# Delta-rule layers: the first keys' convolution, silu and squares ahead of the decay table, and the first head's gate projection beside the first inverse

## The chip, the cores and the metric

The kernel runs on one core of one Trainium2 chip. The metric is the device time of one execution in microseconds (us). TensorE multiplies matrices, VectorE, ScalarE and GpSimd (POOL in the rows) work elementwise, and SyncE (SP) issues the DMAs. Each engine works through its own instructions in the order in which they are written, and semaphores tie the engines together.

## What is computed

The reference is a backbone of four layers over 256 context and 512 latent tokens with 1024 features. Layers 0 and 3 are gated delta-rule mixers, layer 1 a linear recurrence, layer 2 windowed attention. The change touches the delta-rule layers alone. What they compute, cut to the core:

```python
p = h @ w_in
qkv = silu(centred_dwconv(p[..., :CONV_DIM], conv_w))     # width 4, per channel
z = p[..., CONV_DIM:CONV_DIM + VAL_DIM]                    # gate path
q, k = l2norm(q) * 128 ** -0.5, l2norm(k)                  # 8 heads of 128
beta = sigmoid(b);  g = -exp(a_log) * softplus(a + dt_bias)   # per head and direction
gc = cumsum(g per chunk);  decay = exp(gc_i - gc_j) below the diagonal
t_mat = eye + strict(beta k k^T * decay)                   # one triangular system per chunk
sol = triangular_solve(t_mat, [v * beta, k * beta * exp(gc)])
# scan over the chunks, forward and backward in time:
#   v_new = u - w S;  o = q S + (q k^T * decay) v_new;  S = S * d + k^T v_new
out = (rmsnorm(o_forward + o_backward) * silu(z)) @ w_out
```

## The kernel before

One delta-rule layer is `gdn_phase`. It handles the 16 value heads one after the other; two value heads share one query-key head. The 768 tokens are six chunks of 128, and both directions (d = 0 and 1) go side by side. The work is laid out in slots numbered n = -2 to 16, each with 19 positions p. In slot n the scan of head n runs, beside it the inverse of the triangular matrices of head n + 1 (`levels`, positions 2 to 18: seven doubling levels, then three steps of refinement), and in between TensorE is given filling work by a table, `fill_plan`. Its entries are:

- X0, X1: projection of a tile of keys (even n) or queries (odd n) for the first 256 and the other 512 tokens; V0, V1: of a head's values; Z0, Z1: of its gate;
- x0, x1: sums of squares for the norm of keys or queries; G0, G1: Gram matrices (keys with keys, or with queries); k0, k1 and t0, t1: transposes of keys and values; o0, o1: sums for the output's norm.

Entries alternate between two PSUM banks, and an entry waits until ScalarE's `keep` has copied the entry before it out of its bank. Each ScalarE `keep` stands in the position where its entry ends.

Slot -2 is the **table slot**: no inverse and no scan run in it. It computes the decay table of all heads: the projection of the 64 rows a and b (`project`, L476), then softplus and running sums along the tokens (VectorE L1258 to L1273, ScalarE L1066 and L1068), which SyncE writes to DRAM and reads back broadcast over the partitions (L819 to L820, L800). GpSimd adds a mask to what came back (`capped`, L1431), and ScalarE turns it into decay factors (`decay`, L1161). Beside it the slot makes the first keys ready: convolution (`conv`, VectorE L1297 and L1300), silu (`silu_x`, ScalarE L1188), squares (GpSimd L1462), sums x0 and x1 (TensorE L900), logarithm and exponential (ScalarE L1127, L1132), the multiplication (VectorE L1416), Gram matrices G0 and G1 (TensorE L907), their copy (L1118), a mask (VectorE L1400), the product with the decay factors (`matrix`, L1342) and its bfloat16 copy (L1139), with which the first inverse starts (TensorE L938, position 2 of slot -1).

Slot -1 projects the first queries (X0, X1) beside the first inverse. Their weights are loaded by SyncE (`load_x`, L790); in SyncE's order that load stands behind the reload of the next head's sums (`load_g`, L800), and that one waits until `capped(0)` is done.

Several ScalarE functions live in different tables: a program places an ACT_TABLE_LOAD ahead of a function whose table isn't in, and the kernel asks for the one that has both logarithm and exponential (`preload_act_table_set`) at certain points.

In layer 3 the context's output isn't wanted: there Z0 and the context part of the queries fall away, and slot -1 has X1 alone.

Of the kernel before, what the change touches and what calls it, by code (L numbers as in the profile page):

```python
# [26 lines left out]
ALU = mybir.AluOpType  # L27
# [7 lines left out]
T = CTX + SEQ  # L35
# [454 lines left out]
CONVW = T + 2  # L490
# [50 lines left out]
AFTER = {"x": 12, "G": 15, "k": 15, "t": POS - 2}  # L541
FIRST = {"X0": 0, "X1": 1, "V0": 2, "V1": 4, "Z0": 6, "Z1": 8, "x0": 12, "x1": 12, "G0": 16, "G1": 16}
SPLIT = {2: (8,), 4: (5, 6, 8), 6: (4, 5, 6, 7, 8)}
# [3 lines left out]
def fill_plan(last):  # L547
# [7 lines left out]
    for n in range(-2, GU + 1):  # L555
        unit, tile = 0 <= n + 1 < GU, n < 2 * GH - 2
# [17 lines left out]
        if n == -2:  # L574
            order = ["X0", "X1", "V0", "V1"] + ["Z0"] * (not last) + ["Z1", "x0", "x1"]
        for use in order:
# [40 lines left out]
def gdn_phase(env, l, j):  # L617
# [11 lines left out]
    last = l == DEPTH - 1  # L629
# [131 lines left out]
    def vz(n):  # L761

        return -2 if n == -1 else n

    def q_from(n):
        return CTX if last and n % 2 else 0
# [17 lines left out]
    def sync(sp):  # L784
# [38 lines left out]
        for n in SLOTS:  # L823
            m = n + 1
# [17 lines left out]
            if 0 <= m and m + 1 < GU:  # L842
                sp.wait_ge(ad.sem, ad.at(vz(n), "V1"))
                load_v(m + 1)
                sp.wait_ge(ad.sem, ad.at(vz(n), "Z1"))
                load_z(m + 1)
# [210 lines left out]
    def scalar(act):  # L1057
# [6 lines left out]
        def soft():  # L1064
            act.wait_ge(t_dve.sem, t_dve.at("abs"))
            act.activation(R1, R1, ACT.Exp, scale=-1.0).then_inc(*t_act.up("e1"))  # L1066
            act.wait_ge(t_act.sem, t_act.at("e1"))
            act.activation(R1, R1, ACT.Ln, bias=env.epsc[:, 3:4]).then_inc(*t_act.up("l1"))  # L1068
# [133 lines left out]
        for p in range(2):  # L1202
            for use in done[-2, p]:
                keep(-2, use)
        soft()
        for n in SLOTS:
            m = n + 1
            for p in range(POS):
# [12 lines left out]
                if n in U and p % 3 == 1 and p <= 16:  # L1221
                    values(n, p // 3)
                if p == 9 and n in TILES:
                    silu_x(n)
# [8 lines left out]
    def vector(dve):  # L1233
# [19 lines left out]
        dve.tensor_copy(hot[:, 0], env.ident[:, P - 1:P].broadcast_to([P, P])).then_inc(*t_set.up("hot0"))  # L1253
        dve.tensor_copy(hot[:, 1], env.ident[:, 0:1].broadcast_to([P, P])).then_inc(*t_set.up("hot1"))
        dve.wait_ge(t_mm.sem, t_mm.at("rows"))
        dve.wait_ge(t_ld.sem, t_ld.at("al1"))
# [32 lines left out]
        dve.wait_ge(t_dve.sem, t_dve.at("neg"))  # L1289

        convt = env.vec[:, 2 + j, :].rearrange("p (w t) -> p w t", w=4)

        def conv(i, tile, sig, key, lo):
            col = lambda w: convt[:, w, tile:tile + 1]
            acc, pad = v.acc[:, i], v.pad[:, i]
            lo = lo + 2 if lo else 0
            dve.tensor_scalar(acc[:, lo:CONVW], pad[:, lo:CONVW], col(0), None, ALU.mult).then_inc(*sig.up(key, 0))  # L1297
            for w in range(1, 4):
                dve.wait_ge(sig.sem, sig.at(key, w - 1))
                dve.scalar_tensor_tensor(acc[:, lo:CONVW], pad[:, lo + w:w + CONVW], col(w), acc[:, lo:CONVW],  # L1300
                                         ALU.mult, ALU.add).then_inc(*sig.up(key, w))

# [74 lines left out]
        def finish(m):  # L1377

            ot = v.OT[:, m % 2, LO:T]
            dve.wait_ge(ors.sem, ors.at(m))  # L1380
            dve.scalar_tensor_tensor(ot, ot, env.vec[:, 1, GN_ROW + j:GN_ROW + j + 1], v.sq[:, LO:T],
                                     ALU.mult, ALU.mult).then_inc(*og.up(m, 0))
            dve.wait_ge(og.sem, og.at(m, 0))
            dve.wait_ge(aev.sem, aev.at(vz(m - 1), "Z1"))
            dve.tensor_tensor(ot, ot, v.sz[:, m % 2, LO:T], ALU.mult).then_inc(*og.up(m, 1))

        for n in SLOTS:
            m = n + 1
            for p in range(POS):
# [8 lines left out]
                if p == 17 and n % 2 == 0 and n + 2 in U:  # L1398
                    dve.wait_ge(aev.sem, aev.at(n, "G1"))
                    dve.tensor_tensor(v.KK, v.KK, v.offneg.unsqueeze(1).broadcast_to([P, NT, P]), ALU.mult).then_inc(*kkn.up(n // 2 + 1))  # L1400
                if p == 7 and n in TILES:
                    h = (n + 2) // 2
                    dve.wait_ge(aev.sem, aev.at(n, "X1"))
                    dve.wait_ge(sx.sem, sx.at(n - 1, 1))
                    conv(0, h + (8 if n % 2 == 0 else 0), convx, n, q_from(n))
                if p == 9 and n - 1 in U:
# [13 lines left out]
    def gpsimd(pool):  # L1420
        pool.wait_ge(t_set.sem, t_set.at("hot1"))
        pool.wait_ge(t_dve.sem, t_dve.at("neg"))
        idb = env.ident.unsqueeze(1).broadcast_to([P, NT, P])
# [9 lines left out]
        def ones_on_diagonal(m):  # L1433
# [4 lines left out]
            for d in BOTH:  # L1438
                pool.wait_ge(m1.sem, m1.at(m - 1, d))
                pool.tensor_copy(MTb[d], idb).then_inc(*minit.up(m, d, "t"))  # L1440

        capped(0)
        ones_on_diagonal(0)
        for n in SLOTS:
# [10 lines left out]
            if n + 3 in U:  # L1455
                capped(n + 3)
            if n in TILES:
                t = v.k if n % 2 == 0 else v.q
                pool.wait_ge(sx.sem, sx.at(n, 1))
                pool.wait_ge(og.sem, og.at(n - 1, 0))  # L1460
                lo = q_from(n)
                pool.tensor_tensor(v.sq[:, lo:T], t[:, lo:T], t[:, lo:T], ALU.mult).then_inc(*sqx.up(n))  # L1462
            if m in U:
# [1063 lines left out]
```

## Time and profile before

| what | value |
|---|---|
| median of three runs | 3291.44 us (3290.88 to 3293.27) |
| the profiled execution, its own time | 3295.26 us |
| its span, first to last instruction | 3293.5 us |
| TensorE matmuls busy | 3108.8 us, 94% |
| VectorE busy | 1745.3 us, 53% |
| ScalarE busy | 1522.9 us, 46% |
| GpSimd busy | 775.7 us, 24% |
| mean granted TensorE clock | 0.976 |

The profile is one execution. A row of the timeline has the start in us from the start of the span, the length, the engine, the line of the kernel, the operation with its tiles, the shape and how many instructions were merged into the row; in brackets stands how long the engine had been idle before it and what ended that. A merged row carries the shape of its first instruction. Every float32 matmul leaves two records.

### The profile page before, as it was taken

Reading aid. Unit: us, or ns where it says so; the run is one execution under the profiler, and the core shown is the slowest. Engines: PE = TensorE matmul, PEld = TensorE weight load, DVE = VectorE, ACT = ScalarE, POOL = GpSimd, SP = SyncE. Lnnn points to the kernel's source line nnn. Section 1 sums busy time; section 2 is a strip of 40 time slices with the busy share of each in tenths; the row PEclk is TensorE's granted clock in tenths of the full one; section 3 lists DMA queues with packets and bytes.
Section 4 is the critical chain, followed back from the end, with each engine's and each line's share of the span. In section 5 each row is a group of like instructions: output and inputs, shape, how many; then the busy total and the mean of one; then the engine's idle time right before and its main releaser. Section 6 shows DMA issues by size and latency. Waiting matters only on the chain. (4 is left out here: it accounts for less than half of the span.)

```text
span 3293.5 us, 56323 instructions
## 1 busy us (share of the span) xinstructions
PE 3108.8 (94%) x22057; PEld 2038.3 (62%) x22057; DVE 1745.3 (53%) x3545; ACT 1522.9 (46%) x3283; POOL 775.7 (24%) x588
## 2 busy tenths in 40 slices
PE   5878999999999999999999999796999999999998
PEld 2346777777777764455545565443777777777753
DVE  1136666666666652244442344344667767766632
ACT  3135555555555541145532444333556555555521
POOL 0033433333343220001101011003343434343300
PEclk9689999999999999999999999998999999999999
DMA  9911211221121027012302111202122212121135
GB/s 375 321 56 44 70 51 56 60 60 56 48 73 56 29 70 264 3 53 63 132 18 49 33 46 41 82 11 72 49 62 64 64 52 72 52 75 53 43 118 191
DMA packets 224099, 261.97 MB, mean 80 GB/s; under 512 B 19418, under 2 KB 158948, under 8 KB 223716
## 3 DMA queue, kind: packets, MB, share of 16 engines
q1 hardware_dynamic: 223844, 258.46, 24.6%
q8 instruction: 174, 2.85, 0.4%
q14 instruction: 81, 0.66, 0.1%
HBM read 239.15 MB, written 19.27 MB: 78 GB/s over the span
## 5 line engine op out<-in xcount | busy, mean ns | idle before, releaser
L894 PE MATMUL ps<-hT,W 128*128 128x512 f32 (+1 forms) x2656 | 997.4, 506 | 3.2 <-DVEq L192 2.0
L894 PEld LDWEIGHTS ps<-hT,W 128*128 128x128 f32 x2656 | 470.4, 192 | 200.8 <-issue 171.6
L1319 DVE CAST_PREDICATED arena<-mask,ps 128x384 bf16<-128x384 uint32 x448 | 252.6, 564 | 201.7 <-PE ps L963 166.2
L1144 ACT CAST arena<-ps 128x384 bf16<-128x384 f32 x384 | 167.0, 482 | 339.0 <-PE ps L950 338.0
L2355 PE MATMUL ps<-arena 128*128 128x512 f32 x712 | 309.5, 592 | 2.6 <-SPq L192 2.4
L1321 DVE CAST_PREDICATED arena<-mask,ps 128x384 bf16<-128x384 uint32 x448 | 250.2, 558 | 0.0
L2355 PEld LDWEIGHTS ps<-arena 128*128 128x128 f32 x712 | 133.9, 190 | 166.4 <-issue 161.7
L1990 PE MATMUL ps<-hT,W 128*128 128x512 f32 (+1 forms) x608 | 218.2, 493 | 0.8 <-DMA W<-in_att_w_in 0.5
L1431 POOL TENSOR_TENSOR arena<-arena,cst 128x768 f32<-128x768 f32 x64 | 117.1, 1852 | 386.6 <-DVE arena L1288 384.0
L1300 DVE SCALAR_TENSOR_TENSOR arena<-arena,vec 128x770 f32<-128x770 f32 (+1 forms) x192 | 196.2, 1022 | 6.8
L961 PEld LDWEIGHTS ps<-arena 128*128 128x128 bf16 x2304 | 153.1, 98 | 42.4 <-issue 32.5
L963 PEld LDWEIGHTS ps<-arena 128*128 128x128 bf16 x2304 | 146.2, 99 | 53.1 <-issue 48.7
L1358 DVE SCALAR_TENSOR_TENSOR arena<-ps,arena 128x128 f32<-128x128 f32 x320 | 96.8, 343 | 145.5 <-PE ps L1008 145.0
L961 PE MATMUL ps<-arena 128*128 128x64 bf16 x2304 | 165.0, 194 | 5.3 <-ACT arena L1144 5.3
L963 PE MATMUL ps<-arena 128*128 128x64 bf16 x2304 | 164.9, 194 | 0.0
L1365 DVE SCALAR_TENSOR_TENSOR arena<-arena,ps 128x128 f32<-128x128 f32 x256 | 86.3, 342 | 142.7 <-PE ps L1031 113.3
L950 PEld LDWEIGHTS ps<-arena 128*128 128x128 bf16 x2304 | 96.6, 98 | 102.9 <-issue 59.1
L1170 ACT ACTIVATE arena<-ps,arena 128x128 f32<-128x128 f32 x320 | 117.9, 378 | 87.2 <-PE ps L1016 87.1
L1468 POOL TENSOR_TENSOR W<-W,arena 128x768 f32<-128x768 f32 (+1 forms) x64 | 97.4, 1543 | 238.0 <-DVE arena L1416 238.0
L2169 DVE TENSOR_REDUCE arena<-ps 128x1 f32<-128x256 f32 (+2 forms) x96 | 61.6, 641 | 161.9 <-PE ps L2029 100.7
L1990 PEld LDWEIGHTS ps<-hT,W 128*128 128x128 f32 x608 | 107.3, 190 | 63.6 <-issue 52.3
L1462 POOL TENSOR_TENSOR arena<-arena 128x768 f32<-128x768 f32 (+1 forms) x32 | 44.2, 1381 | 432.3 <-ACT arena L1188 432.3
(279 smaller groups left out, 6112.5 us busy)
## 6 DMA issues: line engine op xcount, KB each, us to landing
arena<-in_ada_w SPq DMA_DIRECT2D x24, 2048.0 KB, 19.5
W<-in_gdn_w_in SPq DMA_DIRECT2D x95, 512.0 KB, 4.0
arena<-decay_sums SPq DMA_DIRECT2D x64, 384.0 KB, 4.1
W<-decay_rows SPq DMA_DIRECT2D x64, 384.0 KB, 5.1
arena<-in_gdn_w_out SPq DMA_DIRECT2D x32, 512.0 KB, 10.6
W<-in_gdn_w_out SPq DMA_DIRECT2D x30, 512.0 KB, 3.5
arena<-gated SPq DMA_DIRECT2D x32, 384.0 KB, 8.0
gated<-arena SPq DMA_DIRECT2D x24, 384.0 KB, 2.3
```

The costliest lines, as they stand in the source:

```text
L894: mm = pe.matmul(ps[:, b, 0:t1 - t0], w[:, i, :], env.hT[:, i, t0:t1], start=(i == 0), stop=(i == KD - 1))
L961: pe.matmul(ps[:, 2 * d + 1, c * 64:(c + 1) * 64].rearrange("p (b s) -> p b s", s=s), MTb[d][:, c], xcol[:, c], start=True, stop=True)
L963: mm = pe.matmul(ps[:, 2 * d, c * 64:(c + 1) * 64].rearrange("p (b s) -> p b s", s=s), Xb[d][:, c], tcol[:, c], start=True, stop=True)
L1144: act.copy(half_cols(Xb[d], s, d), ps[:, 2 * d, 0:384].rearrange("p (c b s) -> p c b s", c=NT, s=s)).then_inc(*inxe.up(m, lv, d))
L1170: act.activation(v.VK[:, d], ps[:, 4 + d, P:2 * P], ACT.Copy, scale=sc_col(KDEC, c, m, d)).then_inc(*rve.up(m, s, d, "k"))
L1300: dve.scalar_tensor_tensor(acc[:, lo:CONVW], pad[:, lo + w:w + CONVW], col(w), acc[:, lo:CONVW], ALU.mult, ALU.add).then_inc(*sig.up(key, w))
L1319: dve.copy_predicated(half_cols(Mb[d], s, d), wide(env.m4[:, d, lv]), src_m).then_inc(*inm.up(m, lv, d, "m"))
L1321: dve.copy_predicated(half_cols(MTb[d], s, 1 - d), wide(env.m4[:, 1 - d, lv]), src_t).then_inc(*inm.up(m, lv, d, "t"))
L1431: pool.tensor_tensor(g, g, cap, ALU.add).then_inc(*gcap.up(m, d))
L1468: pool.tensor_tensor(qd, qd, v.q[:, LO:T], ALU.mult).then_inc(*qdd.up(m, d))
L1990: mm = pe.matmul(ps[:, b, 0:t1 - t0], w[:, i, :], env.hT[:, i, t0:t1], start=(i == 0), stop=(i == KD - 1))
L2355: return pe.matmul(ps[:, bank(n) + i, :], g_at(k)[:, t * P:(t + 1) * P], w_at(k)[:, i * 512:(i + 1) * 512], start=(k == first), stop=(k == ...
```

## The change

Within each delta-rule layer:

- VectorE runs the convolution of the first keys (slot -2) ahead of the decay table's steps, not behind them; ScalarE runs its silu ahead of the table's softplus; GpSimd squares it ahead of `capped(0)`, and its wait for the end of the table ("neg") moves behind these.
- In the table slot TensorE gets V0 and V1 together at position 2, x0 and x1 at position 5, G0 and G1 at position 7.
- Z0 and Z1 of the first head leave the table slot and are filled into slot -1, beside the first inverse, behind the queries' projection.
- Two waits that were for Z1 of slot -2 are now for Z1 of slot -1: the load of head 1's gate weights and the first head's last multiplication.

```diff
-FIRST = {"X0": 0, "X1": 1, "V0": 2, "V1": 4, "Z0": 6, "Z1": 8, "x0": 12, "x1": 12, "G0": 16, "G1": 16}
+FIRST = {"X0": 0, "X1": 1, "V0": 2, "V1": 2, "x0": 5, "x1": 5, "G0": 7, "G1": 7}
...
         if n == -2:
-            order = ["X0", "X1", "V0", "V1"] + ["Z0"] * (not last) + ["Z1", "x0", "x1"]
+            order = ["X0", "X1", "V0", "V1", "x0", "x1"]
+        if n == -1:
+            order += ["Z0"] * (not last) + ["Z1"]
...
-                sp.wait_ge(ad.sem, ad.at(vz(n), "Z1"))
+                sp.wait_ge(ad.sem, ad.at(n, "Z1"))
...
+        silu_x(-2)
         soft()
...
-                if p == 9 and n in TILES:
+                if p == 9 and n in TILES and n > -2:
                     silu_x(n)
...
+        dve.wait_ge(t_set.sem, t_set.at("pad"))
+        conv_x(-2)
         dve.wait_ge(t_mm.sem, t_mm.at("rows"))
...
-            dve.wait_ge(aev.sem, aev.at(vz(m - 1), "Z1"))
+            dve.wait_ge(aev.sem, aev.at(m - 1, "Z1"))
...
-                if p == 7 and n in TILES:
-                    h = (n + 2) // 2
-                    dve.wait_ge(aev.sem, aev.at(n, "X1"))
-                    dve.wait_ge(sx.sem, sx.at(n - 1, 1))
-                    conv(0, h + (8 if n % 2 == 0 else 0), convx, n, q_from(n))
+                if p == 7 and n in TILES and n > -2:
+                    conv_x(n)
...
     def gpsimd(pool):
-        pool.wait_ge(t_set.sem, t_set.at("hot1"))
-        pool.wait_ge(t_dve.sem, t_dve.at("neg"))
...
+        squares(-2)
         capped(0)
+        pool.wait_ge(t_set.sem, t_set.at("hot1"))
+        pool.wait_ge(t_dve.sem, t_dve.at("neg"))
         ones_on_diagonal(0)
```

`conv_x` and `squares` hold the lines that stood in the loops before; `squares` is the same wait and multiplication, made a function. Lines of the changed kernel are 2 to 23 higher from L579 on.

The orders below are those of layer 0. TensorE in the table slot, before (L894 is a projection, L476 the rows a and b, L867 and L873 the table's transposes and totals, L900 x0 and x1, L907 G0 and G1):

```order
L476 MATMUL ps<-hT,W 128x512 x8
L894 MATMUL ps<-hT,W 128x256 x8
L867 MATMUL ps<-cst,arena 128x128 x6
L894 MATMUL ps<-hT,W 128x512 x8
L873 MATMUL ps<-arena 128x96 x2
L894 MATMUL ps<-hT,W 128x256 x8
L894 MATMUL ps<-hT,W 128x512 x8
L900 MATMUL ps<-arena,cst 128x256
L900 MATMUL ps<-arena,cst 128x512
L907 MATMUL ps<-arena 128x128 x6
```

and after (L896, L869, L875, L902, L909 are the same operations):

```order
L476 MATMUL ps<-hT,W 128x512 x8
L896 MATMUL ps<-hT,W 128x256 x8
L896 MATMUL ps<-hT,W 128x512 x8
L869 MATMUL ps<-cst,arena 128x128 x6
L875 MATMUL ps<-arena 128x96 x2
L902 MATMUL ps<-arena,cst 128x256
L902 MATMUL ps<-arena,cst 128x512
L909 MATMUL ps<-arena 128x128 x6
```

The gate's two projections are gone from the slot, and V1 stands ahead of the table's transposes.

ScalarE at the front of the table slot, after (L1103 copies X1 out, L1190 is the silu, L1068 and L1070 the softplus, L1076 the exponential of the sums, L1107 the values' copies); before, the rows from L1103 to L1107 had no ACT_TABLE_LOAD among them and the silu stood behind the gate's:

```order
L1103 COPY arena<-ps 128x512
L1190 ACT_TABLE_LOAD
L1190 ACTIVATE arena<-arena 128x256
L1190 ACTIVATE arena<-arena 128x512
L1068 ACT_TABLE_LOAD
L1068 ACTIVATE arena<-arena 128x768
L1070 ACT_TABLE_LOAD
L1070 ACTIVATE arena<-arena,epsc 128x768
L1076 ACT_TABLE_LOAD
L1076 ACTIVATE arena<-arena 64x768
L1107 COPY arena<-ps 128x256
```

Four table loads have come in, one of them between the two functions of the softplus.

ScalarE in slot -1 from the queries' silu (L1190) on, after; L1110 is the gate's silu, L1146 the casts of the inverse's levels, L1200 the values' silu, L1129 and L1134 logarithm and exponential of x0 and x1, L1150 the cast of the first refinement step:

```order
L1190 ACTIVATE arena<-arena 128x512
L1194 ACT_TABLE_LOAD
L1110 ACT_TABLE_LOAD
L1110 ACTIVATE arena<-ps 128x256
L1113 ACT_TABLE_LOAD
L1146 CAST arena<-ps 128x12x32 x2
L1146 CAST arena<-ps 128x6x64 x2
L1200 ACT_TABLE_LOAD
L1110 ACTIVATE arena<-ps 128x512
L1129 ACT_TABLE_LOAD
L1150 CAST arena<-ps 128x768 x2
L1134 ACT_TABLE_LOAD
```

Before, L1192 (now L1194) was followed directly by the casts, and logarithm and exponential stood between the two pairs of casts without a load of their own. On TensorE x1 and one product of G0 now stand between the first refinement step (L975, L976) and the second (L983, L984), and the rest of G0, G1, k0 and k1 behind the second; before, x0 and x1 stood ahead of level 6 and all of G and k between the two steps.

## Rows read from the trace of the kernel before

**Rows 1.** Busy time by stretch: us, engines busy (instructions), PEclk granted clock, DMA share.
```profile
225.70:275.50 49.80, 37.04 (x399) 27.78 (x399) 31.54 (x47) 26.59 (x51) 21.44 (x16) 0.83 0.19 49
2281.10:2326.20 45.10, 33.33 (x376) 24.69 (x376) 30.14 (x47) 24.75 (x48) 19.32 (x16) 0.75 0.21 54
...
232.00:243.00 11.00, 9.83 (x106) 5.20 (x103) 5.97 (x12) 6.29 (x18) 8.95 (x6) 1.00 0.01 1
243.00:256.00 13.00, 5.47 (x98) 4.67 (x96) 10.77 (x15) 5.91 (x9) 2.13 (x1) 0.73 0.47 122
```
**Rows 2.** Timeline of TensorE, layer 0, from the table to the first inverse.
```profile
189.46 1.54 PE L867 MATMUL ps<-cst,arena 128*128 128x128 f32 x6 [6.61 <-DVE arena L1273]
...
199.85 10.51 PE L894 MATMUL ps<-hT,W 128*128 128x256 f32 x32
217.08 2.90 PE L900 MATMUL ps<-arena,cst 128*128 128x256 f32 x4 [6.71 <-POOL arena L1462]
222.71 2.90 PE L907 MATMUL ps<-arena 128*128 128x128 f32 x12 [2.74 <-DVE arena L1416]
225.70 5.92 PE L894 MATMUL ps<-hT,W 128*128 128x256 f32 x18
231.46 0.34 PE L938 MATMUL ps<-identb,arena 128*128 128x64 bf16 x6
```
**Rows 3.** Timeline of VectorE, layer 0: table, convolution, and a later convolution.
```profile
179.45 1.26 DVE L1258 TENSOR_SCALAR arena<-ps,stat 128x256 f32<-128x256 f32 x2 [16.61 <-PE ps L476]
...
202.13 6.43 DVE L1300 SCALAR_TENSOR_TENSOR arena<-arena,vec 128x770 f32<-128x770 f32 x3
...
258.20 3.13 DVE L1300 SCALAR_TENSOR_TENSOR arena<-arena,vec 128x770 f32<-128x770 f32 x3
```
**Rows 4.** Timeline of ScalarE, layer 0, table slot: softplus and decay factors.
```profile
182.61 0.93 ACT L1068 ACTIVATE arena<-arena,epsc 128x768 f32<-128x768 f32 x1
...
221.48 3.60 ACT L1161 ACTIVATE arena<-arena 128x128 f32<-128x128 f32 x12
```
**Rows 5.** Timeline of SyncE and of GpSimd, layer 0: sums, queries' weights, mask.
```profile
192.88 0.82 SPq L800 DMA_DIRECT2D arena<-decay_sums  x2
...
207.12 0.43 SPq L790 DMA_DIRECT2D W<-in_gdn_w_in  x1
...
201.68 4.57 POOL L1431 TENSOR_TENSOR arena<-arena,cst 128x768 f32<-128x768 f32 x2 [201.23 <-DVE arena L1288]
211.95 3.56 POOL L1431 TENSOR_TENSOR arena<-arena,cst 128x768 f32<-128x768 f32 x2 [1.15 <-DMA arena<-decay_sums]
```
**Rows 6.** DMA issues, layer 0 (KB, median us to landing): sums; queries' weights; whole run.
```profile
arena<-decay_sums SPq DMA_DIRECT2D x2, 384.0 KB, 3.9
...
W<-in_gdn_w_in SPq DMA_DIRECT2D x1, 512.0 KB, 6.6
...
W<-in_gdn_w_in SPq DMA_DIRECT2D x95, 512.0 KB, 4.0
```
**Rows 7.** Timeline of slot -1, layer 0: ScalarE, then TensorE.
```profile
252.77 1.28 ACT L1192 ACT_TABLE_LOAD   x1
254.07 0.86 ACT L1144 CAST arena<-ps 128x384 bf16<-128x384 f32 x2
...
267.55 1.56 PE L907 MATMUL ps<-arena 128*128 128x128 f32 x12
269.00 1.21 PE L909 MATMUL ps<-cst,arena 128*128 128x128 f32 x6
272.86 0.49 PE L990 MATMUL ps<-arena 128*128 128x128 bf16 x6 [1.30 <-DVE arena L1330]
```
**Rows 8.** Layer 3: SyncE, the landing of the queries' weights, TensorE.
```profile
2262.24 0.43 SPq L790 DMA_DIRECT2D W<-in_gdn_w_in  x1
...
W<-in_gdn_w_in SPq DMA_DIRECT2D x1, 512.0 KB, 6.8
...
2281.15 5.60 PE L894 MATMUL ps<-hT,W 128*128 128x512 f32 x10
```

More of the change, by code:

```diff
@@ L1254, in vector, with conv, conv_x @@
         dve.tensor_copy(hot[:, 1], env.ident[:, 0:1].broadcast_to([P, P])).then_inc(*t_set.up("hot1"))
+        convt = env.vec[:, 2 + j, :].rearrange("p (w t) -> p w t", w=4)
+        def conv(i, tile, sig, key, lo):
+            col = lambda w: convt[:, w, tile:tile + 1]
+            acc, pad = v.acc[:, i], v.pad[:, i]
+            lo = lo + 2 if lo else 0
+            dve.tensor_scalar(acc[:, lo:CONVW], pad[:, lo:CONVW], col(0), None, ALU.mult).then_inc(*sig.up(key, 0))
+            for w in range(1, 4):
+                dve.wait_ge(sig.sem, sig.at(key, w - 1))
+                dve.scalar_tensor_tensor(acc[:, lo:CONVW], pad[:, lo + w:w + CONVW], col(w), acc[:, lo:CONVW],
+                                         ALU.mult, ALU.add).then_inc(*sig.up(key, w))
+        def conv_x(n):
+            dve.wait_ge(aev.sem, aev.at(n, "X1"))
+            dve.wait_ge(sx.sem, sx.at(n - 1, 1))
+            conv(0, (n + 2) // 2 + (8 if n % 2 == 0 else 0), convx, n, q_from(n))
+        dve.wait_ge(t_set.sem, t_set.at("pad"))
+        conv_x(-2)
         dve.wait_ge(t_mm.sem, t_mm.at("rows"))
@@ L1289, in vector @@
         dve.wait_ge(t_dve.sem, t_dve.at("neg"))
[L1291 to L1301, printed above, removed]
         def levels(m, p):
@@ L1440, in ones_on_diagonal, with squares @@
                 pool.tensor_copy(MTb[d], idb).then_inc(*minit.up(m, d, "t"))
+        def squares(n):
+            t = v.k if n % 2 == 0 else v.q
+            pool.wait_ge(sx.sem, sx.at(n, 1))
+            pool.wait_ge(og.sem, og.at(n - 1, 0))
+            lo = q_from(n)
+            pool.tensor_tensor(v.sq[:, lo:T], t[:, lo:T], t[:, lo:T], ALU.mult).then_inc(*sqx.up(n))
+        squares(-2)
         capped(0)
+        pool.wait_ge(t_set.sem, t_set.at("hot1"))
+        pool.wait_ge(t_dve.sem, t_dve.at("neg"))
         ones_on_diagonal(0)
@@ L1456, in gpsimd @@
                 capped(n + 3)
[L1457 to L1462, printed above, removed]
+            if n in TILES and n > -2:
+                squares(n)
             if m in U:
```

## Prediction

> **What bounds the kernel now.** I read the stretches first, then the timeline of each engine through the table slot of layer 0, then the same in layer 3. Over the whole run TensorE is busy nearly always, but in the two places of this change it isn't: the slot of the first inverse takes 49.8 us in layer 0 and 45.1 in layer 3, with TensorE busy 37.0 and 33.3 of it [rows 1], and the table slot has three holes [rows 2]. TensorE waits 6.61 us for the table's last copy (189.46), runs the gate's Z0 and Z1 for 10.51 us from 199.85, waits 6.71 us for the squares of the first keys (217.08), then 2.74 us for their norm (222.71). At 225.70 the queries' projection starts, and at 231.46 the first inverse. So the end of the table slot hangs on the first keys: their convolution comes only after the table (202.13) and takes 6.43 us for three steps beside GpSimd's mask, where a later one takes 3.13 [rows 3]. What the change can win is the time from the table to 225.70.
>
> **What is moved to the front.** Before the table VectorE is idle for 16.61 us until 179.45, waiting for the rows a and b [rows 3]. One step at about 0.6 and three in 3.13 us put the convolution into that hole, some 3.8 us; it costs nothing there. The silu and the squares follow on ScalarE and GpSimd, which have nothing else to do at that time: GpSimd's first work of the layer is the mask at 201.68, after 201 us of idling [rows 5]. If that cover were gone, the convolution would delay the table by its 3.8 us.
>
> Not free is one table load. Silu throws out the table that holds logarithm and exponential together, so a load of 1.28 us (the length of a load in [rows 7]) now stands between the two functions of the softplus, at 182.61 [rows 4], on the chain that makes the sums. The load ahead of the first of them and the one ahead of the next exponential fall into waits. The sums come 1.28 us later in each layer.
>
> **What is next late.** Without the gate and with the keys ready, TensorE has x0, x1, G0 and G1 behind the table's totals. V1 runs ahead of the table's transposes, in the 6.61 us hole. The transposes start at about 190.8, copies and totals bring x0 to about 194, and from x0's start to G1's end it was 217.08 to 225.61, 8.5 us [rows 2]. With 1 us for the table's last steps, which now stand between, G1 ends at about 203.7. The inverse's input needed the stretch from G1's end to 231.46 at most, 5.85 us; the 3.60 us of decay factors [rows 4], which ran beside x and G before, now come in behind G1. That gives 213.2 at the latest.
>
> But the queries' projection must come first, and its weights are late. Their load was issued at 207.12, 0.87 us after the mask of head 0 ended (201.68 + 4.57) [rows 5], because SyncE has it behind the reload that waits for the mask. The mask is no longer held up by the end of the table, only by the sums: issued at 192.88 + 1.28 = 194.16, the second 0.4 later, landed after 3.9 [rows 6], so about 198.5. The mask itself takes 3.56 us alone and 4.57 beside the convolution [rows 5]; VectorE now has one multiplication beside it, and I take 4.1, nearer to the middle. So 202.6, the load at 203.5, only 3.6 us earlier than before. It landed after 6.6 us, together with the same two neighbours as it will have now, against 4.0 in the median of all such loads [rows 6]; I take 6.6 and arrive at 210.1. The projection starts there, not at 225.70: 15.6 us won. The first inverse follows 5.8 us later as before (231.46 - 225.70), at about 216, so the 213.2 above is covered.
>
> In layer 3 the same chain holds. The load at 2262.24 also moves 3.6 us forward, lands after 6.8, at about 2265.4, and TensorE began its projection there at 2281.15 [rows 8]: 15.7 us. Since TensorE has then been idle for some 5 us, more of this projection may run at 1.2 GHz than before, where G0 and G1 ran directly ahead of it (222.71, 225.70). Bounds are 0 and 2.9 us a layer, half of the 5.8; I take 0.6. The table slots together save 31.3 - 1.2 = about 30 us.
>
> **What the slot of the first inverse pays.** Z0 and Z1 are 10.5 us of matmuls in layer 0 and, with 512 of 768 tokens, 7.0 in layer 3. They are dealt out one to four at a time between the levels. From 243 to 256 TensorE was busy 5.47 of 13 us [rows 1], waiting for VectorE's convolution and ScalarE's tables, so most of them fit. A group of them stretches a level by up to 1.7 us, and the granted clock pays part back: it was 0.73 in that stretch, a mix of 2.4 and 1.2 GHz, and 1.00 from 232 to 243, where TensorE was busy 9.83 of 11 us.
>
> ScalarE gets two table loads and a silu for Z0 ahead of the casts at 254.07 [rows 7], about 2.9 us more, of which the earlier copy of X1 (the projection is packed a little closer) gives back 1.5. At the end of the slot x1, its logarithm, a new load of 1.28, the exponential and the multiplication all stand between the first refinement step and the second. From x0's start to G0 that chain took 5.6 us for both (217.08 to 222.71); for x1 alone some 4.2, with the load 5.5, with VectorE's next subtraction 6.3. Before, G and k filled 267.55 to 270.21, 2.7 us, in that place. So 3.6 more; the warmer clock in the step ahead gives back about 1.5. G and k then stand before the third step, where TensorE idled 1.30 (272.86), and their copies hold up ScalarE's last casts by about 1. Sum for layer 0: +3, from 0 (all in idle time) to +7.
>
> In layer 3 x1 stays at position 12, but Z1's silu and x1's logarithm and exponential bring three loads, 3.8 us, into the chain of casts; about half was idle time. I take +2, from 0 to +4.
>
> A page speaks against all of these loads. The Trainium skill (ScalarE: Activation LUTs, What ACT_TABLE_LOAD costs) gives a switch 1283 ns for the load and about 1380 for a drain, 2.66 us in all. Here the cast at 254.07 starts 0.02 us after the load's end [rows 7], so the trace shows the load without that drain. By the page's figure each load on the path would cost 1.4 us more; see the rival below.
>
> **Sum.** -30 + 3 + 2 = -25 us. Against the profiled execution (span 3293.5, itself 3295.26) that is 3270; the median of the runs lies 3.8 lower, and 3291.4 - 25 = 3266.5.
>
> **Rivals.**
> *The weights land sooner.* If the queries' load takes the 4.0 us of the median instead of 6.6 and 6.8, the projection starts 2.7 us earlier in each layer: 3261. Against it: the reload ahead and the rows behind it are the same transfers.
> *The gate's work lies on the path after all.* TensorE takes its instructions in order, and each group of Z could hold up the level behind it by its full length: 10.5 + 7.0 instead of 5: 3279. For it: the levels wait in turn for all three engines. Against it: TensorE's 12.8 and 11.8 us of idle time in these slots [rows 1].
> *Loads drain.* One load a layer on the sums' chain and about three in slot -1, eight in all at 1.4 more: 3277. The gap of 0.02 us speaks against it.
> *Slower: the clock stays at 1.2 GHz through the first inverse.* TensorE's 37.0 us at a mean clock of 0.83 are 30.7 at 2.4 GHz, with the gate 41.2, at 1.2 GHz 82; that is 33 more than 49.8. In layer 3, 25 + 7 become 64, 19 more than 45.1. Together +52 - 30: 3313. It decides once the two slots together get 30 us longer. For it: TensorE now idles right before the projection. Against it: before, too, it idled there and the clock was full again by 232 [rows 1].
> *The front is not what ends the slot.* If the convolution, silu or squares ran late (a wait I misread), the projection would start where it did: within 0.2% of before.
>
> **How the numbers follow.** Forecast 0.76, weights sooner 0.08, gate on the path 0.08, drains 0.03, clock 0.03, no effect 0.02. The forecast's own terms reach from -33 (slots unchanged, mask 3.56, clock at once) to about -17 (+7, +4, cold projections); both ends at once are unlikely. The range 3256 to 3278 takes in the sooner weights, the drains and nearly the serial gate. A measurement of this kernel can tell about 0.2%, 6.6 us, from no change. Faster 0.95, same 0.02, slower 0.03.
>
> **What would show it.** In the profile after: the convolution's three steps at 3.1 us in all, ending before the table's first step; a table load between the softplus's functions and the sums about 1.3 later; the mask directly behind the sums' landing; the queries' projection waiting for its DMA near 210 and 2265, and not for GpSimd or VectorE; the first inverse starting some 15 us earlier in each layer; its slot 2 to 3 us longer, with x1's exponential in front of the second refinement step. I would be wrong if the projection waited for something else than its weights, if slot -1 grew by more than 7 us, or if what is won came back in a later slot, where head 1's gate weights and queries now come later in SyncE's order.

## The result and the profile after

The changed kernel takes 3272.04 us in the median (3268.95 to 3275.18), beside 3293.27 for the kernel before on the same chip: a ratio of 0.9921, with a 95% interval from 0.9908 to 0.9933. A second comparison, with the experiments, gave 0.9937 (0.9925 to 0.9949). The forecast was 3266.5 with a range from 3256 to 3278: the sign and the range hold, and the gain, 21.2 us in the first comparison and 19.7 in the second, is 4 to 5 us smaller than the 25 forecast.

To read what single stretches won, four lengths are enough, two for each delta-rule layer. **A** runs from the first matmul of the rows a and b (L476) to the first matmul of the first inverse (L938 before, L940 after): the rest of the table slot. **B** runs from there to the first matmul of the second head's inverse: slot -1. The next slot lasted 60.8 us in layer 0 and 56.1 in layer 3 in every kernel of this study, within 0.02 us. From the start of that slot to the start of layer 1 it was 1138.7 us before and 1137.6 in the changed kernel, and in layer 3 to the end of the span 962.4 and 962.6, so what was won did not come back in a later slot.

| kernel | A, layer 0 | B, layer 0 | A, layer 3 | B, layer 3 | sum |
|---|---|---|---|---|---|
| before | 62.53 | 48.89 | 62.24 | 44.51 | 218.17 |
| changed | 48.60 | 52.68 | 47.75 | 46.34 | 195.37 |
| changed, profiled again | 48.76 | 52.64 | 47.86 | 46.33 | 195.59 |

On the page, the busy times over the whole run are now (TensorE had 3108.8 us before):

```profile
PE 3100.7 (95%) x22057; PEld 2030.0 (62%) x22057; DVE 1740.8 (53%) x3545; ACT 1537.7 (47%) x3296; POOL 773.4 (24%) x588
```

TensorE's timeline after, in layer 0 from the table's transposes to the first inverse and then the same end in layer 3 (L869 and L875 are the table's, L902 x0 and x1, L909 G0 and G1, L896 a projection). These rows answer to [rows 2, 8]:

```profile
188.63 0.88 PE L869 MATMUL ps<-cst,arena 128*128 128x128 f32 x6 [1.02 <-DVE arena L1296]
190.69 0.69 PE L875 MATMUL ps<-arena 128*128 128x96 f32 x4 [1.18 <-DVE arena L1300]
191.21 1.48 PE L902 MATMUL ps<-arena,cst 128*128 128x256 f32 x4
196.32 2.25 PE L909 MATMUL ps<-arena 128*128 128x128 f32 x12 [3.63 <-DVE arena L1424]
208.01 7.56 PE L896 MATMUL ps<-hT,W 128*128 128x256 f32 x18 [9.44 <-DMA W<-in_gdn_w_in]
215.41 0.34 PE L940 MATMUL ps<-identb,arena 128*128 128x64 bf16 x6
...
2258.06 6.54 PE L896 MATMUL ps<-hT,W 128*128 128x512 f32 x10 [8.96 <-DMA W<-in_gdn_w_in]
2264.43 0.34 PE L940 MATMUL ps<-identb,arena 128*128 128x64 bf16 x6
```

Of the three holes of [rows 2], that of 6.61 us is down to 1.02, that of 6.71 is gone, and that of 2.74 is now 3.63. Behind them stands one long wait of 9.44 us, and it is for a DMA: the queries' weights. VectorE's, ScalarE's, GpSimd's and SyncE's rows show how it came about; they answer to [rows 3 to 5]:

```profile
167.68 0.62 DVE L1264 TENSOR_SCALAR arena<-arena,vec 128x770 f32<-128x770 f32 x1 [8.33 <-issue]
168.34 3.14 DVE L1267 SCALAR_TENSOR_TENSOR arena<-arena,vec 128x770 f32<-128x770 f32 x3
177.33 1.26 DVE L1281 TENSOR_SCALAR arena<-ps,stat 128x256 f32<-128x256 f32 x2 [5.85 <-PE ps L476]
...
179.62 0.84 ACT L1068 ACTIVATE arena<-arena 128x768 f32<-128x768 f32 x1 [5.87 <-DVE arena L1283]
180.48 1.28 ACT L1070 ACT_TABLE_LOAD   x1
181.78 0.93 ACT L1070 ACTIVATE arena<-arena,epsc 128x768 f32<-128x768 f32 x1
...
196.79 3.57 POOL L1437 TENSOR_TENSOR arena<-arena,cst 128x768 f32<-128x768 f32 x2 [22.75 <-DMA arena<-decay_sums]
...
201.24 0.43 SPq L792 DMA_DIRECT2D W<-in_gdn_w_in  x1
```

The convolution (L1264, L1267) ends at 171.5, ahead of the table's first step at 177.33. A table load of 1.28 us stands between the softplus's two functions. The mask (L1437) follows the sums' landing and takes 3.57 us, and the queries' load (L792) is issued behind it, at 201.24. All of this is what the prediction listed as the signs of its being right.

### The profile page after: what moved, and what is told of

Same layout as the page of the kernel before. It is cut to its first block and busy times, and to the rows that moved or that the text cites. A ratio compares the mean times of both kernels' runs of the same rounds, so it can differ in the third digit from the quotient of the medians.

```text
span 3273.4 us, 56337 instructions
## 1 busy us (share of the span) xinstructions
PE 3100.7 (95%) x22057; PEld 2030.0 (62%) x22057; DVE 1740.8 (53%) x3545; ACT 1537.7 (47%) x3296; POOL 773.4 (24%) x588
## 5 line engine op out<-in xcount | busy, mean ns | idle before, releaser
L896 PE MATMUL ps<-hT,W 128*128 128x512 f32 (+1 forms) x2656 | 1000.6, 506 | 21.4 <-DMA W<-in_gdn_w_in 18.4
L896 PEld LDWEIGHTS ps<-hT,W 128*128 128x128 f32 x2656 | 470.6, 193 | 214.8 <-issue 184.6
L1146 ACT CAST arena<-ps 128x384 bf16<-128x384 f32 x384 | 166.9, 482 | 348.4 <-PE ps L952 347.2
L1267 DVE SCALAR_TENSOR_TENSOR arena<-arena,vec 128x770 f32<-128x770 f32 (+1 forms) x192 | 189.7, 988 | 6.8
L1466 POOL TENSOR_TENSOR arena<-arena 128x768 f32<-128x768 f32 x64 | 117.0, 1828 | 65.2 <-ACT arena L1141 65.2
```

The source lines that it names most:

```text
L896: mm = pe.matmul(ps[:, b, 0:t1 - t0], w[:, i, :], env.hT[:, i, t0:t1], start=(i == 0), stop=(i == KD - 1))
L1146: act.copy(half_cols(Xb[d], s, d), ps[:, 2 * d, 0:384].rearrange("p (c b s) -> p c b s", c=NT, s=s)).then_inc(*inxe.up(m, lv, d))
L1466: pool.tensor_tensor(NAT[d], NAT[d], NATb[d], ALU.subtract).then_inc(*nlo.up(m, d, "rest"))
```

## The experiments

All kernels are compared by the four lengths. Their times stand with them.

| kernel | A, layer 0 | B, layer 0 | A, layer 3 | B, layer 3 | sum | median, us | ratio to before |
|---|---|---|---|---|---|---|---|
| e1 | 38.23 | 57.27 | 37.99 | 50.86 | 184.35 | 3259.97 | 0.9893 (0.9879 to 0.9907) |
| e2 | 47.23 | 48.73 | 46.64 | 44.86 | 187.46 | 3267.76 | 0.9907 (0.9894 to 0.9920) |
| e3 | 62.86 | 53.97 | 63.08 | 46.56 | 226.47 | 3302.99 | 1.0019 (1.0011 to 1.0028) |
| e4 | 47.84 | 51.40 | 47.87 | 46.32 | 193.43 | 3272.24 | 0.9919 (0.9895 to 0.9943) |
| e5 | 47.07 | 52.63 | 46.53 | 46.33 | 192.56 | 3273.24 | 0.9929 (0.9916 to 0.9941) |
| e7 | 38.10 | 56.50 | 38.04 | 50.93 | 183.57 | 3258.12 | 0.9879 (0.9857 to 0.9901) |
| e8 | 36.56 | 56.81 | 35.82 | 50.94 | 180.13 | 3257.14 | 0.9877 (0.9854 to 0.9900) |
| e9 | 36.53 | 53.81 | 35.83 | 50.98 | 177.15 | 3250.94 | 0.9864 (0.9840 to 0.9887) |
| e10 | 36.90 | 56.75 | 37.96 | 50.10 | 181.71 | 3258.68 | 0.9886 (0.9871 to 0.9900) |
| e11 | 36.55 | 51.38 | 35.86 | 50.49 | 174.28 | 3251.12 | 0.9862 (0.9848 to 0.9877) |
| e13 | 35.66 | 53.23 | 35.98 | 47.81 | 172.68 | 3250.16 | 0.9864 (0.9846 to 0.9883) |

**Does the order of the load set the first inverse? (e1)** SyncE issues the queries' weights ahead of the table's DMAs:

```diff
+        sp.wait_ge(ad.sem, ad.at(-2, "X1"))
+        load_x(-1)
         sp.wait_ge(t_dve.sem, t_dve.at("gcb"))
...
-            if n + 1 in TILES:
+            if n > -2 and n + 1 in TILES:
```

> The changed kernel with one thing more: SyncE issues the load of the first queries' weights ahead of the sums' write and reload, behind the first keys' projection, and no longer behind the mask. Theory (these weights alone set the start of the first inverse): TensorE's 9.4 us and 9.0 us waits for them vanish, the queries' projection follows directly behind the last product of G (198.6 us in layer 0), and the first inverse starts when its own input is cast, at about 206 in place of 215.4. That is 8 to 9.4 us in each of two layers, 16 to 19 us less than the changed kernel's 3272: about 3254. Rival (another thing is late just behind the weights, GpSimd or the reload): the wait only changes its name, and the time is 3266 to 3272.

TensorE's rows of e1 have G and the projection (L898) with no wait between them:

```profile
198.35 2.90 PE L911 MATMUL ps<-arena 128*128 128x128 f32 x12 [3.63 <-DVE arena L1426]
201.05 6.19 PE L898 MATMUL ps<-hT,W 128*128 128x256 f32 x18
207.07 0.34 PE L942 MATMUL ps<-identb,arena 128*128 128x64 bf16 x6
```

A is 10.4 and 9.8 us shorter than in the changed kernel, a little more than the 8 to 9.4 expected. So the wait for the weights is what set it, as the prediction said. But B grew by 4.6 and 4.5 us, so that only 11.0 of 20.1 us are left, where the theory had 16 to 19. Where they went is seen in the queries' convolution (VectorE L1269) and GpSimd's rows beside it, then in a stretch of e1 (its columns are the stretch, its length, busy time and instructions of PE, PEld, DVE, ACT and POOL, the granted clock, the DMA share and GB/s), and last in the stretch of the changed kernel that answers to it:

```profile
218.03 6.25 DVE L1269 SCALAR_TENSOR_TENSOR arena<-arena,vec 128x770 f32<-128x770 f32 x3
...
218.75 2.23 POOL L1473 TENSOR_TENSOR arena<-arena 128x768 bf16<-128x768 f32 x1
220.95 5.00 POOL L1439 TENSOR_TENSOR arena<-arena,cst 128x768 f32<-128x768 f32 x2
...
225.80:231.50 5.70, 5.30 (x37) 3.73 (x37) 0.78 (x2) 5.19 (x7) 1.61 (x2) 0.50 0.00 0
```

```profile
230.80:236.00 5.20, 4.67 (x46) 2.95 (x46) 2.49 (x7) 4.70 (x7) 1.47 (x1) 1.00 0.01 4
```

The first inverse now starts while GpSimd still works on masks and on the first matrix. The convolution takes 6.25 us, not 3.1, where it lies beside them; TensorE waits for it, and then runs at a granted clock of 0.50 (1.2 GHz), where it had 1.00 (2.4 GHz). In layer 3 it is the same: first VectorE and TensorE of e1, then TensorE's row of the changed kernel that answers to the second.

```profile
2255.79 5.44 DVE L1269 SCALAR_TENSOR_TENSOR arena<-arena,vec 128x512 f32<-128x512 f32 x3
2262.22 0.35 PE L954 MATMUL ps<-arena 128*128 128x64 bf16 x6 [3.93 <-DVE arena L1334]
```

```profile
2278.54 0.35 PE L952 MATMUL ps<-arena 128*128 128x64 bf16 x6 [0.88 <-DVE arena L1332]
```

Up to this wait e1's slot -1 in layer 3 is as quick as the changed kernel's, within 0.1 us. The wait costs it 3.1 us, and the step behind it 1.5 more at a granted clock of 0.61: 4.5 in all. Later waits give back 2.7 of it, and a first refinement step that ran cold, too, costs as much again. e7, e10 and e13 test this reading.

**What does the gate's move cost? (e2, e3)** e2 undoes it within the changed kernel, with the gate behind G and not in its old place ahead of x0, which was not run; it also loads the table with logarithm and exponential behind the gate's silu (not shown below). e3 makes the move alone in the kernel before.

```diff
-FIRST = {"X0": 0, "X1": 1, "V0": 2, "V1": 2, "x0": 5, "x1": 5, "G0": 7, "G1": 7}
+FIRST = {"X0": 0, "X1": 1, "V0": 2, "V1": 2, "x0": 5, "x1": 5, "G0": 7, "G1": 7, "Z0": 14, "Z1": 14}
...
-        if n == -1:
-            order += ["Z0"] * (not last) + ["Z1"]
...
+        if n == -2:
+            small = ["G0", "G1"] + ["Z0"] * (not last) + ["Z1"]
```

> The changed kernel with the second half of the change undone: the first head's gate projection stands in the table slot again, now behind G, where TensorE waits 9.4 and 9.0 us for the queries' weights; its silu stands behind the decay factors. Theory (in slot -1 the gate costs the 3.8 and 1.8 us by which the slot grew, and in the wait it is hidden): slot -1 is as short as before again, the projection starts at 208 to 209 in layer 0 and runs warm (1.6 us less of it): 4 to 7 us less than the changed kernel, about 3266. Rival (slot -1 grew by the colder clock and not by the gate, or the gate's silu holds up the casts of the inverse's input): 3270 to 3276.

TensorE's rows of e2: gate and projection are one row without a wait.

```profile
196.25 2.28 PE L909 MATMUL ps<-arena 128*128 128x128 f32 x12 [3.63 <-DVE arena L1424]
198.32 15.80 PE L896 MATMUL ps<-hT,W 128*128 128x256 f32 x50
213.96 0.34 PE L940 MATMUL ps<-identb,arena 128*128 128x64 bf16 x6
```

B falls by 3.95 and 1.48 us, to within 0.4 of the lengths of before (48.73 and 44.86 now). A falls too, by 1.4 and 1.1, since the gate fills the wait and keeps the projection from starting cold: it starts 1.7 and 0.9 us later but takes 4.3 and 4.4 us at a granted clock of 1.00, not 7.4 and 6.4. The sum is 7.9 us less, a little beyond the 4 to 7 expected. So the second half of the change, the gate's move into slot -1, costs time against leaving it in the wait.

```diff
-            order = ["X0", "X1", "V0", "V1"] + ["Z0"] * (not last) + ["Z1", "x0", "x1"]
+            order = ["X0", "X1", "V0", "V1", "x0", "x1"]
+        if n == -1:
+            order += ["Z0"] * (not last) + ["Z1"]
```

> The kernel before with the gate's move alone: Z0 and Z1 go from the table slot to slot -1, convolution, silu and squares stay behind the table. Theory: TensorE waits for the first keys' squares until 217 anyway, so the table slot wins nothing, and slot -1 pays 3.8 and 1.8 us, and 1 to 2 us more a layer for a projection that starts cold: 3293.3 + 6 to 9, about 3300. Rival (the gate is what ended the table slot): about 10 us less than before, 3283.

```profile
215.62 2.90 PE L902 MATMUL ps<-arena,cst 128*128 128x256 f32 x4 [17.45 <-POOL arena L1464]
```

TensorE waits 17.45 us for the squares where it waited 6.71 before [rows 2]: the hole is larger and ends at nearly the same place (47.5 us behind the first matmul of L476, 48.2 before). A grows by 0.3 and 0.8 us, B by 5.1 and 2.1, 8.3 in all, within the 6 to 9 expected, and the kernel is slower than before.

**What does the table load between the softplus's functions cost? (e5)**

```diff
-            if n == -1 or last and n > -2:
+            if n < 0 or last:
                 hold(env, act)
                 act.preload_act_table_set(LNEXP)
```

> The changed kernel with the table that holds both logarithm and exponential loaded right behind the first silu: the load of 1.28 us between the two functions of the softplus disappears, and the one ahead of the next exponential too. Theory (the sums, the mask and so the load of the queries' weights follow each other): the first inverse starts 1.3 us earlier in each layer, 2.6 us in all, about 3269.5. Rival by the rule of a drain at each load (some 2.66 us per switch on the path): 5.3 us, about 3266.7. Rival (the weights land when the DMA engines have carried what is ahead of them): no change, 3272.

```profile
172.61 1.28 ACT L1194 ACT_TABLE_LOAD   x1
179.76 0.84 ACT L1068 ACTIVATE arena<-arena 128x768 f32<-128x768 f32 x1 [5.87 <-DVE arena L1283]
180.64 0.94 ACT L1070 ACTIVATE arena<-arena,epsc 128x768 f32<-128x768 f32 x1
```

The projection starts 1.43 and 1.14 us earlier, 2.57 in all, and A falls by 1.53 and 1.22, 2.75 in all: about the load's length of 1.28 twice, and not the 5.3 of loads with a drain. The table's chain does reach the first inverse through the mask and the weights' load, which is issued 1.35 and 1.24 us earlier. The times (3273.24, 0.9929) don't resolve it.

**Why did slot -1 grow? (e4)** In layer 0, x0 and x1 go ahead of level 6:

```diff
-            order += ["Z0"] * (not last) + ["Z1"]
+            order += ["Z1"] if last else ["Z0"]
...
-            if fresh:
+            if fresh or n == -1 and not last:
                 add("Z1", bank, at, at + 3 - len(normed))
```

> The changed kernel with another order in slot -1 of layer 0 alone: x0 and x1 at position 12 with Z1 dealt out around them, as in the later slots, in place of x0 behind the whole of Z1; layer 3 as in the changed kernel. Theory (slot -1 grew by 3.8 us because logarithm, exponential and two table loads of the queries' norm stand in front of the second refinement step): slot -1 of layer 0 gets 2 to 4 us shorter (52.7 us becomes about 49.5), layer 3 stays at 46.3, and the time falls by as much, to about 3269. Rival (it grew because TensorE has 10.5 us more to do beside the inverse): slot -1 of layer 0 stays at 52 to 53 us.

B of layer 0 falls by 1.3 us, less than the 2 to 4 expected; layer 3 stays, as it should. Level 6 starts 4.4 us later (30.78 us after the first inverse, 26.41 in the changed kernel) and what follows it is 5.7 us shorter. From the first refinement step to the end of the slot it is now 18.0 us, as before (17.8), where the changed kernel has 21.5. So the growth did lie behind the first refinement step, where the norm's chain stands, as the theory said. Moved, the chain stands in front of another step, and 2.3 us come in there: the first refinement step starts 33.44 us after the first inverse, 31.18 in the changed kernel.

**Is GpSimd beside the convolution what e1 gave back? (e7, e10, e13)** e7 lets GpSimd square the queries ahead of head 2's mask:

```diff
+            if n == -1:
+                squares(n)
             if n + 3 in U:
                 capped(n + 3)
-            if n in TILES and n > -2:
+            if n in TILES and n > -1:
```

> The kernel with the weights first (e1) and one thing more: in slot -1 GpSimd squares the queries before it adds head 2's mask, not behind it. In e1 that mask (5.00 us in place of 3.60) lay beside the queries' convolution (6.25 us in place of 3.13), and slot -1 was 4.6 us longer than in the changed kernel in both layers. Theory (this collision is what gave back the gain): the convolution takes 3.1 us, slot -1 is back at 52.7 and 46.3 us, so 9 us less than e1, about 3251. Rival (slot -1 is longer since everything in it now starts earlier than the queries' reload or head 1's inputs allow): the convolution is quick and slot -1 stays above 55 and 49 us, about 3259.

The convolution still took 4.83 us: it now lay beside GpSimd's work on the first matrix (L1471, L1473). The mask slowed another step instead, the product with the decay factors (L1355): 3.54 us for two, 1.82 in e1. B fell by 0.8 us in layer 0 and not at all in layer 3. This doesn't decide, since the collision was still there. Nor does e10, which moves the copies of the unit matrix to the front and lets head 2's mask wait for the convolution:

```diff
+        pool.wait_ge(t_set.sem, t_set.at("hot1"))
+        ones_on_diagonal(0)
         squares(-2)
...
+            if n == -1:
+                pool.wait_ge(convx.sem, convx.at(n, 3))
             if n + 3 in U:
                 capped(n + 3)
```

> The kernel with the weights first (e1), and GpSimd kept clear of the queries' convolution: its first copies of the unit matrix stand at the front of the layer, where it is idle, so that its work on the first matrix ends some 5 us earlier, and head 2's mask waits until the convolution is done. In e1 and e7 the convolution took 6.25 and 4.83 us beside GpSimd (3.13 without it), TensorE waited 2.9 us and more for it, and the granted clock fell to 0.50 and 0.70 in the 6 us behind it. Theory (collision and cold clock together are what slot -1 grew by in e1): the convolution takes 3.1 and 2.3 us, the clock stays at 1.00 there, slot -1 is back at 52.7 and 46.3 us, 9 us less than e1: about 3251. Rival (slot -1 is longer for another reason, for instance the reload of head 1's weights or the decay factors): the convolution is quick, and slot -1 stays at 56 and 50 us or more: about 3258.

GpSimd's first row of slot -1 in e10 says why:

```profile
206.14 3.60 POOL L1439 TENSOR_TENSOR arena<-arena,cst 128x768 f32<-128x768 f32 x2 [5.44 <-DMA arena<-decay_sums]
```

Head 1's mask now waits for its reload, which SyncE issues only after head 0's mask, and the work behind it is as late as before. e13 (on the base of e11, below) takes that away:

```diff
         load_g(0)
+        sp.wait_ge(gl.sem, gl.at(0, 1))
+        load_g(1)
...
-            if n + 3 in U:
+            if n > -2 and n + 3 in U:
```

> e11 with head 1's sums reloaded as soon as head 0's have landed, not after head 0's mask. In e10 and e11 GpSimd wasn't clear of the queries' convolution after all: head 1's mask waited 5.4 us for that reload, so GpSimd's work on the first matrix still lay beside the convolution (4.84 and 4.03 us) and the granted clock still fell to 0.72 and 0.50 behind it. Theory (collision and cold clock are what layer 3's slot -1 grew by): GpSimd is done before the convolution starts, which takes 3.1 and 2.3 us, the clock stays at 1.00, and slot -1 of layer 3 goes from 50.5 to 46.3 to 47.5 us; layer 0's, 51.4 already, to 49 to 51. The sum is 3.5 to 6 us less than e11, about 3246. Rival (layer 3's slot -1 has grown for another reason): the convolution is quick and slot -1 of layer 3 stays above 49 us, about 3250.

Layer 3, the convolution and the stretch behind it: first e11, then e13.

```profile
2248.09 4.03 DVE L1269 SCALAR_TENSOR_TENSOR arena<-arena,vec 128x512 f32<-128x512 f32 x3
...
2253.00:2259.00 6.00, 5.46 (x37) 3.06 (x38) 1.08 (x4) 4.85 (x6) 3.82 (x3) 0.50 0.01 3
```

```profile
2248.35 2.33 DVE L1271 SCALAR_TENSOR_TENSOR arena<-arena,vec 128x512 f32<-128x512 f32 x3
...
2251.50:2256.00 4.50, 3.69 (x42) 2.14 (x42) 1.80 (x5) 3.39 (x5) 3.30 (x3) 1.00 0.01 4
```

With GpSimd out of the way the convolution takes 2.33 us, the clock behind it stays at 1.00, and B of layer 3 falls from 50.49 to 47.81. Of the 1.47 us that remain over the changed kernel's 46.34, all lies in the first level: TensorE waits 1.40 us there for the cast of the second direction's input, which isn't ready when the first inverse starts so early. e1 had no such wait (the second direction's first matmul came 0.43 us behind the first one's, 0.35 in the changed kernel), so this is a price of e13's own earlier start. What e1 gave back in layer 3, the wait behind the convolution and the cold clock, is gone: from the second level on e13's steps follow each other as in the changed kernel, within 0.1 us.

In layer 0 the same edit made the convolution quick too (3.13 us), but B rose from 51.38 to 53.23, and the sum of the four lengths fell by 1.6 us only, where 3.5 to 6 were expected. Up to level 5 it is 1.9 us ahead of e11; from level 5 to level 6, where e4's order puts the norm's chain, it needs 11.4 us in place of 7.6, at a granted clock of 0.70. In e4 itself this stretch takes 11.1 us, at 0.69, and all of e13's slot is 1.8 us longer than e4's, 1.5 of it by the wait in the first level. So the collision is gone here too, and e13 pays the full price of e4's order; why e11 escaped it, at a granted clock of 1.00, was not separated.

**What the pieces give together (e8, e9, e11).** e8 is e7 with e5's edit, e9 is e8 with e4's, e11 is e10 with both.

> e7 with one table load behind the first silu in place of three (as in e5). With the weights early it is no longer the queue behind the mask that starts the inverse, but TensorE's own work: it runs without holes over 1.1 us from the rows a and b to the transposes. Theory: the table is 1.3 us earlier, of which TensorE can use about 1.0 in each layer: 2 us less than e7, about 3249. Rival (the first inverse waits for the projection, 6.2 us on TensorE behind G, alone, and G comes no earlier): no change from e7.

A falls by 1.5 and 2.2 us, 3.8 in all, and B stays: more than the 2 expected.

> e8 with the order of e4 in slot -1 of layer 0. Theory: as much as e4 gives against the changed kernel, 2 to 4 us less than e8, about 3246, since slot -1 is the same slot in both. Rival (the order's gain and the mask's are the same waiting time): no change from e8.

B of layer 0 falls by 3.0 us, as expected, and more than the 1.3 in e4 alone.

> e10 with one table load behind the first silu (e5) and the order of e4 in slot -1 of layer 0. Theory (the three gains add up: the table 1.3 to 2 us earlier in each layer, the order 2 to 3 us in layer 0): 5 to 7 us less than e10, about 3245. Rival (with GpSimd clear the order gains only what it gives alone, 1.3 us): about 3247.5.

The sum is 7.4 us less than e10's and the time 7.6, a little beyond the expected 5 to 7. e9, e11 and e13 are the best versions, 3250 to 3251 us, 1.36 to 1.38% below the kernel before; the times don't tell them apart.

**How far one profile can be trusted (e12: the changed kernel again).**

> The changed kernel itself, as a measure beside e10 and e11: some 0.992 of the kernel before, and by its rows a first inverse 48.6 and 47.8 us behind the rows a and b and a slot -1 of 52.7 and 46.3 us. Rival (the numbers of one profiled execution vary by more than the differences read from them): more than 1 us off in one of the four.

The four lengths came within 0.16 us of the first profile. Its time was 3277.29 us beside 3296.98. A is not always that steady: in e4, whose edit leaves the table slot alone, A of layer 0 came out 0.76 us shorter than in the changed kernel, because the projection behind the wait took 6.6 us and not 7.4. So a difference in A below about 0.8 us says nothing.

## Why the prediction came out as it did

**What ends the slot: right.** The projection starts when its weights land, and nowhere earlier. Counted from the first matmul of L476 (168.92 before, 166.81 after), the prediction's 210.1 is 41.18 us, and the row shows 208.01 - 166.81 = 41.20. For layer 3 it was 2265.4 - 2224.34 = 41.06 against 41.38. Two of its parts were off and cancelled: the mask took 3.57 us, not 4.1, and its sums came a few tenths later. The weights took 6.6 us to land, as taken. e1 shows that the reason was the true one.

**The table slots: -28.4, not -30.** A fell by 13.9 and 14.5 us. Of the missing 1.6, 1.4 is the term for the cold clock, taken at 0.6 a layer. The projection's stretch in layer 0, then in layer 3 (columns as in [rows 1]):

```profile
208.01:215.41 7.40, 7.40 (x19) 5.52 (x19) 0.00 (x0) 0.37 (x1) 7.26 (x5) 0.59 0.53 150
2258.06:2264.43 6.37, 6.37 (x10) 2.68 (x11) 0.00 (x0) 0.00 (x0) 6.23 (x6) 0.68 0.44 172
```

They took 7.40 and 6.37 us where they had taken 5.76 and 5.43: 1.6 and 0.9 more, at a granted clock of 0.59 and 0.68. The bounds were 0 and 2.9 us; the value was chosen too close to the lower one. The prediction counted on a wait of some 5 us (its 203.7 and 210.1 give 6.4); it was 9.44 and 8.96. In layer 0 G1 ended 31.8 us behind the first matmul of L476 and not 34.8, as the 203.7 says.

**Slot -1: +5.6, not +5.** B grew by 3.8 and 1.8 us against +3 and +2. In layer 0 the total is closer than its parts, which is luck. The terms listed for it (1.4 ahead of the casts, 3.6 less 1.5 in front of the second refinement step, 1 behind it) add up to 4.5 as they are written, and not to 3. Of the 1.4 nothing was seen: the first refinement step starts 31.18 us after the first inverse, 31.10 before. The second starts 1.8 us later than before, and the third 3.9. What was listed for the second is there, the norm's logarithm and exponential with a load of their own ahead of the multiplication, and TensorE waiting for it. ScalarE, VectorE and TensorE at that place:

```profile
251.06 0.69 ACT L1129 ACTIVATE arena<-ps,epsc 128x512 f32<-128x512 f32 x1
251.76 1.28 ACT L1134 ACT_TABLE_LOAD   x1
253.06 0.84 ACT L1134 ACTIVATE arena<-arena 128x768 f32<-128x768 f32 x1
...
253.93 0.96 DVE L1424 TENSOR_TENSOR arena<-arena 128x768 f32<-128x768 f32 x1 [6.48 <-ACT arena L1134]
...
255.04 0.74 PE L909 MATMUL ps<-arena 128*128 128x128 f32 x2 [4.02 <-DVE arena L1424]
```

Behind that wait the second refinement step ran cold, which the prediction did not count: first after, then before.

```profile
255.82:258.35 2.53, 2.53 (x24) 2.53 (x25) 1.01 (x2) 0.80 (x1) 2.53 (x2) 0.50 0.03 6
```

```profile
270.06:271.50 1.44, 1.44 (x26) 1.32 (x23) 0.00 (x0) 1.06 (x3) 0.00 (x0) 1.00 1.01 252
```

That is 1.1 of the 2.1 us that came in between the second step and the third. In layer 3 the slot is 2.6 us behind at the start of the first refinement step, and 0.8 of it comes back in that step. e2 confirms the sizes by taking the gate out (3.95 and 1.48 us); in e3, where it is put in alone, it costs more, 5.1 and 2.1.

**The rivals.** The weights landed after about 6.6 us, not 4.0; in e1, issued ahead of the sums and rows, the same load took 4.1. The gate did not cost its full 17.5 us. The clock did not stay low: B's mean is 0.97 in layer 0 and 0.93 in layer 3. Loads did not drain: the load at 180.48 starts 0.02 us after the function ahead of it ends (179.62 + 0.84), the function behind it starts at 181.78, 0.02 us after its end, and e5's two loads were worth 2.75 us together. The Trainium skill (ScalarE: Activation LUTs, What ACT_TABLE_LOAD costs) has a drain on top of the load; no row here shows it. The front is what was needed: the gate's move alone (e3) won nothing.

**The sum.** In the two layers 22.8 us were won, 2.2 less than forecast: 1.6 in the table slots, 1.4 of it by the cold projections, and 0.6 by slot -1. Between the two profiled executions (spans 3293.5 and 3273.4 us) the other stretches add 2.7 us: 5.7 from the start of layer 1 to that of layer 3, which the change doesn't touch (see the last section), less 2.1 ahead of layer 0's L476 and 1.1 in its later slots, plus 0.2 at the end. The executions behind the medians were not profiled one by one, so that this also explains the medians is not shown. The small end of the gain is summed wrongly in the prediction: -31.3, two cold projections of 2.9, +7 and +4 give -14.5 and not -17; the range to 3278 still takes it in.

## What to carry to other kernels

When a chain is moved forward, ask what is late next, and follow it to the queue it stands in: here the next limit was a load that needed nothing from the chain, but stood behind a mask in SyncE's order, and moving it was worth another 11 us. Work moved into a slot that looks half idle has a price, and work taken out of a wait left TensorE cold for what followed (a projection of 7.4 us, 4.3 with the gate ahead of it). A stage that starts earlier meets other neighbours: e1 won 20 us ahead of slot -1 and lost 9 in it, because its convolution then lay beside GpSimd, and TensorE ran cold behind the wait for it.

## What the runs showed of the hardware

In these runs VectorE's steps with two operands took about twice as long beside GpSimd's: the convolution 6.25 us for 3.13 in layer 0 and 5.44 for 2.33 in layer 3, the product with the decay factors 3.54 for 1.82, while GpSimd's mask took 5.00 for 3.60. VectorE's predicated copies out of PSUM ran at 0.54 to 0.59 us with or without GpSimd. The Trainium skill (SBUF — State Buffer, Who interferes with whom) says that the two contend for a port that one of them locks; here both became slower together. In e10, however, the convolution's first step, which reads one tensor, took 1.58 us for 0.61 beside a step of GpSimd that kept its 1.64.

Layer 2's attention has the same instructions in all these kernels, but from the first matmul of layer 1 (L476) to that of layer 3 it took 804.5 to 807.3 us in eleven of the fourteen profiles and 811.0, 810.9 and 811.7 in the other three: both of the changed kernel and e4. Of the first, 132.0 us in attention have a granted clock of 0.95; before, the same stretch took 128.0 at 0.99:

```profile
1986.70:2118.70 132.00, 113.18 (x626) 65.95 (x624) 52.99 (x142) 59.15 (x128) 6.68 (x4) 0.95 0.17 63
```

```profile
2000.00:2128.00 128.00, 108.64 (x627) 64.08 (x626) 52.96 (x142) 59.22 (x128) 6.70 (x4) 0.99 0.17 64
```

What decides between the two is open. It is some 5 us of the changed kernel's profiled time, more than the error of the sum (2.2 us in the two layers, 3.8 in the medians), and it is why the lengths A and B, and not the times, were compared here.
